# Latents before context, a first group of one chunk, and ranking in three parts: a change of order in a fused backbone kernel

## The chip, the core and the metric

One core of one Trainium2 chip runs the whole program. The core has TensorE (PE), VectorE (DVE), ScalarE (ACT), GpSimd (POOL) and SyncE (SP), each with its own instruction queue, and 16 DMA engines that all queues share. The time is that of the device, in microseconds, from the program's start to its end. Durations of single instructions come from one profiled execution.

## What is computed

One layer on 256 context tokens and 1024 latent tokens of width 1024, all in float32, cut to what matters here:

```
h    = rmsnorm(x) * (1 + sc1) + sh1             # modulation from silu(cond) @ w_mod
proj = h @ w_in                                 # u v zb q k rv rg_f rg_b gates
y_a  = gelu(u) * spatial_mix(layernorm(gelu(v)))  # inside 128-token chunks
y_b  = pool_mix(zb)                             # windows over the grid or the context
y_c  = retention(q, k, rv), forward and backward, chunk by chunk
x    = x + gt1 * ((ga*y_a + gb*y_b + gc*y_c) @ w_out)
h2   = rmsnorm(x) * (1 + sc2) + sh2
# PEER, for each token and each of 8 heads: top 16 of each of two score lists,
# top 16 of their 256 sums -> 16 experts of 16384
act  = gelu(u_tab[expert] . h2);  w = softmax(score) * act
x    = x + gt2 * sum(w * v_tab[expert])
y    = rmsnorm(x, final_g)
```

The context starts its retention from zero and its last states are an output. The latents start from `state_ret`, an input, so the two kinds of tokens need nothing of each other.

## The kernel before

The 1280 tokens are ten chunks of 128: chunks 0 and 1 are context, 2 to 9 latents. `Plan` writes down one list of events; each engine's code walks the same list and takes its part of each event, so the list is the order on every engine.

**The front.** `stage(0)` is the retention and pooling of the context, `stage(1)` that of the latents (`hq`, `hk`, `hv` project a head; `sA` and `sB` are a step of the scan over chunks; `z`, `pm`, `pw` pool). `group(k)` takes the chunks of `GROUPS[k]` through gates, mixing, output projection and second norm (`v u ga mix rg gc gb tr wo h2a h2b h2c`), and then through the ranking: `wq` projects the queries of a pair of heads, `top` picks the experts of one head on VectorE (two lists of 128, one of 256, indices into `idxR`), `gsm` is the softmax. The before-kernel's groups are (0, 1), (2, 3), (4, 5, 6), (7, 8, 9), its order stage 0, group 0, transposes of the latents, stage 1, groups 1 to 3.

**Weights.** All weights come in units of 2 MB into `ring`, two buffers. SyncE issues unit u + 1 at the first event of unit u, after the last tile of unit u - 1 is filled (`load_unit`). A group needs 20 units (16 for its body, 4 `wq`), whatever number of chunks it has; each unit gives one tile of 8 matmuls of 512 columns a chunk. The modulation is computed from 12 units: four `wmod` at the start and eight `late`, two a head, inside stage 0; their matmuls have only 2 columns.

**Rows.** A row of experts is 128 experts, one a partition: two for each of 64 tokens. A chunk has 128 tokens x 128 experts, so 128 rows, and the whole has 1280. For a row GpSimd issues one indirect DMA of 128 x 8 KB, 1.05 MB, into one of 8 `slots` (L824); VectorE multiplies and sums the first half with `h2R` (L1334); ScalarE makes the weights (L863, L864, L868); PE adds the second half, weighted, into two banks (L1076). In the list ScalarE's part of a row stands one row behind VectorE's, PE's three. Then the slot is free. `merge` deals the rows out between the front's events: those of a group go beside the work from its own first ranked pair to the next group's.

**Where it waits.** PE waits for `unit_in`, VectorE and ScalarE for the tile in PSUM. A row may be fetched once its pair of heads is ranked (`idx_done`), and 8 rows ahead of PE at most (`row_free`). SyncE walks its events in order too: among the loads of a group are inputs (`inb`, four buffers), for which it waits until VectorE has used the buffer (L771 to L774).

## Time and profile before

| | us |
|---|---|
| median of 3 runs | 5166.15 (5166.11 to 5167.98) |
| the profiled execution | 5165.88 |
| its span | 5164.3 |
| PE busy | 4033.5 (78%) |
| VectorE busy | 2746.2 (53%) |
| ScalarE busy | 1589.5 (31%) |
| GpSimd busy | 1572.7 (30%) |
| moved by DMA | 1683.17 MB, mean 326 GB/s |

The busy shares are means over stages with different limits, so the table of stages is the view to begin with. Its boundaries are the first evictions of each stage on ScalarE: stage 0 from 84.3 us, its pooling from 278.9, group 0 from 322.9, ranking 0 from 565.5, stage 1 from 861.8, its pooling from 1285.2, then group and ranking in turn, and from 4343.0 us on nothing but rows, the tail.

### The profile page before, as it was taken

How to read it: one execution, taken by the hardware profiler on the slowest of the kernel's cores; microseconds unless marked ns; L12 is line 12 of the kernel's file. 1: busy time of each engine (PE TensorE's matmuls, PEld its weight loads, DVE VectorE, ACT ScalarE, POOL GpSimd, SP SyncE). 2: the span in 40 equal slices, each digit the busy share in tenths (PEclk: the TensorE clock that was granted, in tenths of full speed). 3: DMA queues.
4: the chain of work that ended last, by engine and by line, in shares of the span. 5: the costliest groups of instructions: out<-in, count | busy, mean ns of one | idle time of the engine just before them, and what ended most of it. 6: DMA issues, size and time to landing. Idle time of an engine off the chain costs nothing. (4 is left out here: it accounts for less than half of the span.)

```text
span 5164.3 us, 45554 instructions
## 1 busy us (share of the span) xinstructions
PE 4033.5 (78%) x12653; PEld 1720.1 (33%) x12653; DVE 2746.2 (53%) x6701; ACT 1589.5 (31%) x4943; POOL 1572.7 (30%) x1306
## 2 busy tenths in 40 slices
PE   8999646999999975499986655899885555667666
PEld 8955313665444432134432111334331121111110
DVE  0012594344323448845448888454557897544444
ACT  1110134333212223332333433332343333333333
POOL 0000021222212223234333333344343333555454
PEclk9799867999999997699998877999997776666666
DMA  4454656677878887799998998999999977999998
GB/s 159 151 188 169 248 218 228 238 273 277 314 265 335 328 332 305 270 368 380 385 387 355 356 386 331 402 404 393 391 417 374 362 308 305 408 421 421 408 421 357
DMA packets 281741, 1683.17 MB, mean 326 GB/s; under 512 B 29008, under 2 KB 62864, under 8 KB 102800
## 3 DMA queue, kind: packets, MB, share of 16 engines
q0 software_dynamic: 184320, 1342.26, 65.8%
q1 hardware_dynamic: 89152, 314.60, 16.0%
q10 hardware_dynamic: 8016, 23.42, 1.4%
q8 instruction: 101, 1.65, 0.1%
q14 instruction: 152, 1.25, 0.1%
HBM read 1642.38 MB, written 37.78 MB: 325 GB/s over the span
## 5 line engine op out<-in xcount | busy, mean ns | idle before, releaser
L824 POOL DMA_INDIRECT slots<-in_peer,idxR x1280 | 1567.4, 1225 | 3541.0 <-PE ps L1076 2748.1
L1076 PE MATMUL ps<-slots,lhs 128*64 128x512 f32 x5120 | 1632.8, 756 | 993.9 <-ACT lhs L868 979.0
L1334 DVE CUSTOM_DVE_ANT_0 slots<-slots,h2R 128x1024 f32<-128x1024 f32 x1280 | 1530.3, 1224 | 855.5 <-issue 815.5
L1064 PE MATMUL ps<-ring,arena 128*128 128x512 f32 (+1 forms) x4700 | 1834.9, 546 | 38.6 <-DMA ring<-in_wq 18.8
L1064 PEld LDWEIGHTS ps<-ring,arena 128*128 128x128 f32 x4700 | 890.5, 193 | 1004.5 <-issue 936.3
L1076 PEld LDWEIGHTS ps<-slots,lhs 128*64 128x64 f32 x5120 | 341.0, 159 | 2142.5 <-ACT lhs L868 1752.5
L863 ACT ACTIVATE gelus<-dots 128x1 f32<-128x1 f32 x1280 | 255.9, 200 | 1656.9 <-DVE dots L1334 1644.2
L868 ACT ACTIVATE lhs<-fold,wgts 128x64 f32<-128x64 f32 x1280 | 445.2, 348 | 41.9
L864 ACT ACTIVATE wgts<-gelus,gsmR 128x1 f32<-128x1 f32 x1280 | 377.1, 295 | 42.1
L1064 PE MATMUL ps<-scond,ring 128*128 128x2 f32 x768 | 141.5, 322 | 18.5 <-ACT scond L838 18.5
L1064 PEld LDWEIGHTS ps<-scond,ring 128*128 128x128 f32 x768 | 141.9, 291 | 18.7 <-ACT scond L838 18.5
L1064 PE MATMUL ps<-arena,ring 128*128 128x512 f32 (+1 forms) x384 | 145.0, 533 | 1.4 <-ACT arena L939 1.4
L1022 ACT ACTIVATE tmp<-ps 128x512 f32<-128x512 f32 x60 | 35.8, 597 | 319.1 <-PE ps L1064 319.1
L1567 DVE SCALAR_TENSOR_TENSOR tmp<-tmp,ps 128x512 f32<-128x512 f32 x40 | 27.5, 687 | 197.4 <-ACT tmp L1027 197.4
L1334 DVE DVE_READ_ACCUMULATOR2_ANT dots<- 128x1 f32 x1280 | 104.5, 82 | 0.0
L1064 PEld LDWEIGHTS ps<-arena,ring 128*128 128x128 f32 x384 | 74.0, 196 | 71.9 <-issue 67.5
L1519 DVE TENSOR_TENSOR inb<-ps,inb 128x512 f32<-128x512 f32 x20 | 13.8, 691 | 152.1 <-PE ps L1064 145.9
L1545 DVE SCALAR_TENSOR_TENSOR arena<-tmp,arena 128x512 f32<-128x512 f32 x20 | 13.8, 692 | 146.5 <-ACT tmp L1022 146.5
L1046 ACT ACTIVATE arena<-ps 128x512 f32<-128x512 f32 x40 | 23.7, 592 | 217.5 <-PE ps L1064 217.4
L1027 ACT ACTIVATE tmp<-ps 128x512 f32<-128x512 f32 x40 | 23.9, 597 | 210.7 <-PE ps L1064 210.7
L863 ACT ACT_TABLE_LOAD x61 | 78.3, 1283 | 29.2 <-DVE dots L1334 28.1
L1603 DVE TENSOR_TENSOR arena<-ps,arena 128x512 f32<-128x512 f32 x20 | 13.8, 691 | 125.6 <-PE ps L1064 75.8
(173 smaller groups left out, 2304.7 us busy)
## 6 DMA issues: line engine op xcount, KB each, us to landing
ring<-in_whead SPq DMA_DIRECT2D x24, 2048.0 KB
ring<-in_wa SPq DMA_DIRECT2D x24, 2048.0 KB
ring<-in_wq SPq DMA_DIRECT2D x16, 2048.0 KB
slots<-in_peer,idxR POOLq DMA_INDIRECT x1280
ring<-in_wlate SPq DMA_DIRECT2D x16, 1024.0 KB
ring<-in_wgc SPq DMA_DIRECT2D x16, 1024.0 KB
ring<-in_wgb SPq DMA_DIRECT2D x8, 2048.0 KB
ring<-in_wout SPq DMA_DIRECT2D x8, 2048.0 KB
```

The lines of the kernel that those rows point to most:

```text
L824: g.indirect_dma_start(out=slots[:, R % SLOTS, :], out_offset=None, in_=a["peer"], in_offset=bass.IndirectOffsetOnAxis(ap=idxR[:, c % KEEP ...
L863: st.link(A_(gelus[:, n:n + 1], dots[:, n:n + 1], ACT.Gelu_apprx_tanh))
L864: st.link(A_(wgts[:, n:n + 1], gelus[:, n:n + 1], ACT.Copy, scale=gsmR[:, c % KEEP, g2, col:col + 1]))
L868: A_(lhs[:, n, :], fold[:, :], ACT.Copy, scale=wgts[:, n:n + 1]).then_inc(s["w_done"], 1)
L1022: A_(tmp[:, ev.x % TMPS, :], bank(t), ACT.Tanh, scale=0.5).then_inc(freed[t % BANKS], 1)
L1027: A_(tmp[:, ev.x % TMPS, :], bank(t), ACT.Tanh, scale=0.5).then_inc(s["gate_done"], 1)
L1046: A_(qp[:, m % 2, :], bank(t), ACT.Copy).then_inc(freed[t % BANKS], 1)
L1064: done = mm(out, lhsT, rhs, start=n == 0, stop=n == len(pairs) - 1)
L1076: done = mm(ps[j * HALF:(j + 1) * HALF, g2, :], lhs[:, R % LHS, :], slots[:, R % SLOTS, D + j * UW:D + (j + 1) * UW], start=start, stop=stop)
L1334: v.tensor_tensor_reduce(out=u, in0=u, in1=h2R[:, g2, :], scale=1.0, scalar=0.0, op0=ALU.mult, op1=ALU.add, accum_out=dots[:, R % LHS:R % ...
L1519: v.tensor_tensor(inb[:, y % 2, :].rearrange("p (c d) -> p c d", c=2), bank(t + n).rearrange("p (c d) -> p c d", c=2), scale, ALU.mult).th ...
L1567: v.scalar_tensor_tensor(out=gate, in0=gate, scalar=1.0, in1=bank(t), op0=ALU.add, op1=ALU.mult).then_inc(freed[t % BANKS], 1)
```

## The change

The order of the work, the groups and the ranking's grain change; what is computed stays. Line numbers in the new kernel are 8 to 19 higher.

- Groups are (2), (0, 1), (3, 4, 5), (6, 7), (8, 9): five, so 100 units of group weights where there were 80. Rows are counted by place p in this order, not by chunk.
- All five pairs of chunks of x are loaded, normalised and transposed at the start; x, the masks `m8` and the position `grid` lie in the row slots, since no row is there yet. The transposed context goes to memory and comes back (`cin`) after group 0.
- The order is stage 1 (with the eight `late` units), group 0, stage 0, groups 1 to 4. The first row waits for the masks and the transposed chunks to be out.
- `top` is three events, `topa` (the two lists), `topb` (the sums and their top 16), `topc` (indices, softmax), and rows may stand between them.

```diff
-GROUPS = ((0, 1), (2, 3), (4, 5, 6), (7, 8, 9))
+GROUPS = ((2,), (0, 1), (3, 4, 5), (6, 7), (8, 9))
+ORDER = tuple(c for cs in GROUPS for c in cs)
+FIRST = (1, 0)
...
-            if G_ == 0:
+            if G_ == FIRST[0]:
                 self.add("late", 1, ("late", 2 * h), j=2 * h, pe=9.8, dve=.2)
...
-        if 1 <= k < len(GROUPS) - 1:
+        if k == 0:
+            self.add("cin", g=1)
+        elif k < len(GROUPS) - 1:
             self.add("gin", g=k + 1)
             self.add("gln", g=k + 1)
...
-                    self.add("top", g=k, i=at, h=2 * pair + hd, j=hd, c=cs[i], z=4 * cs[0] + at,
-                             y=self.at["rank", k, at], act=.8 * (hd == 0), dve=10.0)
+                    for part in "abc":
+                        self.add("top" + part, g=k, i=at, h=2 * pair + hd, j=hd, c=cs[i], p=BASE[k] + i,
+                                 z=4 * BASE[k] + at, y=self.at["rank", k, at],
+                                 act=.8 * (hd == 0 and part == "c"), dve=3.3)
...
-        self.hs(0)
-        for u in range(4):
-            self.add("mod", 1, ("wmod", u), j=u, pe=9.8, dve=.2)
-        self.ht(0)
+        for p in (1, 2, 3, 4, 0):
+            self.hs(p)
+            if p < 4:
+                u = p - 1 if p else 3
+                self.add("mod", 1, ("wmod", u), j=u, pe=9.8, dve=.2)
+        for p in (1, 2, 3, 4, 0):
+            self.ht(p)
+        self.stage(1)
+        self.group(0)
         self.stage(0)
-        self.group(0)
-        self.hs(1)
-        self.hs(2)
...
-        self.stage(1)
         for k in range(1, len(GROUPS)):
             self.group(k)
...
+                elif k == "cin":
+                    sp.wait_ge(s["hT_out"], 16 * NC)
+                    for c in GROUPS[0]:
+                        sp.wait_ge(x1_out[c], 16)
+                    sp.wait_ge(s["h2_done"], BASE[1])
+                    for c in range(CC):
+                        sp.dma_start(hT[0][:, :, c * P:(c + 1) * P], hTd[c]).then_inc(s["hg_in"], 16)
...
+                if R == 0:
+                    pool.wait_ge(s["m8_out"], 16)
+                    pool.wait_ge(s["hT_out"], 16 * NC)
```

Three places in the built order. First PE, where the latents' retention of head 0 begins (`ps<-arena,ring` and `ps<-ring,arena` are projections, L1141 and L1147 a scan step's transposes and scores, `slots,lhs` a row). Before:

```order
149 L1064 MATMUL ps<-ring,arena 128x256 x16
150 L1076 MATMUL ps<-slots,lhs 64x512 x4
151 L1141 MATMUL ps<-ident,arena 128x128 x2
152 L1147 MATMUL ps<-arena 128x128 x2
153 L1141 MATMUL ps<-ident,arena 128x128 x2
154 L1147 MATMUL ps<-arena 128x128 x2
```

and now:

```order
4 L1073 MATMUL ps<-ring,arena 128x256 x64
5 L1152 MATMUL ps<-ident,arena 128x128 x2
6 L1158 MATMUL ps<-arena 128x128 x2
7 L1073 MATMUL ps<-scond,ring 128x2 x32
8 L1152 MATMUL ps<-ident,arena 128x128 x2
9 L1158 MATMUL ps<-arena 128x128 x2
```

The rows have gone from between the tiles, and a late unit, 32 matmuls of two columns, stands between the first and the second step.

Second PE in group 0, from the mixing to the transposes of the merged branches (L1064 with 512 columns: gates, with 256: the `gc` gates). Before:

```order
83 L1229 MATMUL ps<-arena,mix 128x256 x8
84 L1064 MATMUL ps<-ring,arena 128x512 x32
85 L1064 MATMUL ps<-ring,arena 128x256 x32
86 L1064 MATMUL ps<-ring,arena 128x512 x32
87 L1064 MATMUL ps<-ring,arena 128x256 x32
88 L1064 MATMUL ps<-ring,arena 128x512 x32
89 L1239 MATMUL ps<-ident,arena 128x128 x16
```

and now:

```order
261 L1240 MATMUL ps<-arena,mix 128x256 x4
262 L1073 MATMUL ps<-ring,arena 128x512 x16
263 L1073 MATMUL ps<-ring,arena 128x256 x16
264 L1073 MATMUL ps<-ring,arena 128x512 x16
265 L1073 MATMUL ps<-ring,arena 128x256 x16
266 L1073 MATMUL ps<-ring,arena 128x512 x16
267 L1250 MATMUL ps<-ident,arena 128x128 x8
```

The same units feed half the matmuls: 8 for a unit where there were 16.

Third VectorE, inside the ranking of one head (`cand` are the 256 sums, `nmax` ends the second part). Before, in ranking 2:

```order
2295 L1343 MAX_INDEX ti<-tv,rest 128x8
2296 L1354 CAST tf<-ti 128x32
2297 L1355 TENSOR_TENSOR cand<-tv 128x256
2298 L1339 MAX bv<-cand 128x8
2299 L1340 MAX_INDEX bp<-bv,cand 128x8
2300 L1341 MATCH_REPLACE cand<-bv,cand 128x256
2301 L1342 MAX bv<-cand 128x8
2302 L1343 MAX_INDEX bp<-bv,cand 128x8
2303 L1359 TENSOR_SCALAR nmax<-bv 128x1
2304 L1361 TENSOR_SCALAR ab<-bp 128x16
```

and now, in ranking 1 (`ISA`, two to a row, is the product with a row):

```order
1203 L1354 MAX_INDEX ti<-tv,rest 128x8
1204 L1345 ISA slots,dots<-slots,h2R 128x1024
1205 L1345 ISA dots 128x1
1206 L1368 CAST tf<-ti 128x32
1207 L1369 TENSOR_TENSOR cand<-tv 128x256
1208 L1350 MAX bv<-cand 128x8
1209 L1351 MAX_INDEX bp<-bv,cand 128x8
1210 L1352 MATCH_REPLACE cand<-bv,cand 128x256
1211 L1353 MAX bv<-cand 128x8
1212 L1354 MAX_INDEX bp<-bv,cand 128x8
1213 L1373 TENSOR_SCALAR nmax<-bv 128x1
1214 L1345 ISA slots,dots<-slots,h2R 128x1024
```

A row now stands at each of the two cuts inside a head's ranking.

In all, the order places the rows so (rows of experts beside each stage):

| stage | before | now |
|---|---|---|
| ranking 0 | 36 | 12 |
| transposes; the second of the two stages | 94 | 21 |
| its pooling | 50 | 11 |
| group 1, ranking 1 | 59, 75 | 65, 77 |
| group 2, ranking 2 | 139, 158 | 139, 198 |
| group 3, ranking 3 | 200, 151 | 189, 138 |
| group 4, ranking 4 | - | 133, 94 |
| after the front | 318 | 201 |

## Rows read from the trace of the kernel before

**Rows 1.** Stages: start:end, length, busy us (instructions) of PE, PEld, DVE, ACT, POOL; then clock, DMA share, GB/s.
```profile
84.30:278.90 194.60, 192.50 (x912) 173.68 (x911) 18.02 (x64) 22.16 (x70) 0.00 (x0) 0.73 0.41 151
...
322.90:565.50 242.60, 231.26 (x625) 117.84 (x624) 51.48 (x88) 27.70 (x46) 0.00 (x0) 0.97 0.49 181
565.50:861.80 296.30, 147.57 (x458) 60.53 (x458) 225.43 (x778) 102.37 (x255) 50.89 (x50) 0.70 0.63 230
861.80:1285.20 423.40, 420.36 (x1686) 253.90 (x1687) 155.92 (x329) 148.29 (x514) 95.64 (x85) 1.00 0.73 261
1285.20:1567.00 281.80, 277.42 (x774) 117.03 (x774) 73.17 (x121) 61.70 (x190) 49.52 (x50) 0.99 0.78 288
1567.00:1873.10 306.10, 293.80 (x863) 128.35 (x864) 123.43 (x212) 77.27 (x227) 73.96 (x59) 0.98 0.89 343
1873.10:2189.30 316.20, 170.82 (x515) 60.69 (x516) 251.38 (x818) 99.93 (x296) 80.05 (x75) 0.73 0.77 295
2189.30:2696.10 506.80, 492.00 (x1505) 207.98 (x1505) 248.84 (x427) 161.51 (x497) 187.55 (x139) 0.98 0.96 377
2696.10:3196.10 500.00, 295.47 (x962) 101.92 (x963) 429.86 (x1316) 185.19 (x577) 172.30 (x158) 0.78 0.91 359
3196.10:3838.20 642.10, 566.98 (x1746) 225.57 (x1746) 324.89 (x552) 216.75 (x686) 258.52 (x200) 0.96 0.98 397
3838.20:4343.00 504.80, 291.95 (x932) 99.40 (x932) 426.37 (x1307) 180.73 (x559) 165.46 (x153) 0.75 0.85 336
```

**Rows 2.** The tail, instructions of L1334 alone: VectorE busy (two instructions a row), clock, share, GB/s.
```profile
4343.00:5151.20 808.20, 392.21 (x636) 0.65 1.00 412
```

**Rows 3.** Part 3 of the page: DMA queue, packets, MB, share of 16 engines' span.
```profile
q0 software_dynamic: 184320, 1342.26, 65.8%
q1 hardware_dynamic: 89152, 314.60, 16.0%
```

**Rows 4.** Timeline of PE, modulation and the context stage: start us, us, what [idle before].
```profile
18.50 54.78 PE L1064 MATMUL ps<-scond,ring 128*128 128x2 f32 x256 [18.50 <-ACT scond L838]
...
109.99 11.03 PE L1064 MATMUL ps<-scond,ring 128*128 128x2 f32 x64
120.88 1.20 PE L1164 MATMUL ps<-arena,tmp 128*128 128x256 f32 x2
...
126.14 7.26 PE L1064 MATMUL ps<-arena,ring 128*128 128x256 f32 x32
```

**Rows 5.** The eviction of transposed x on ScalarE: durations in ns, min/median/max.
```profile
L939 ACT ACTIVATE arena<-ps,mod,s x40: 546/563/594, 74.3 to 854.4; 128x256 f32<-128x256 f32 x40
```

**Rows 6.** Timeline of PE in the latents' scan, head 0 (L1076 is a row of experts).
```profile
950.62 1.03 PE L1170 MATMUL ps<-arena,tmp 128*128 128x256 f32 x4
...
952.24 1.08 PE L1076 MATMUL ps<-slots,lhs 128*64 128x512 f32 x4
...
955.08 1.03 PE L1170 MATMUL ps<-arena,tmp 128*128 128x256 f32 x4
...
957.32 0.67 PE L1164 MATMUL ps<-arena,tmp 128*128 128x256 f32 x2 [1.21 <-DVEq L1500]
```

**Rows 7.** A weight unit: its issue on SyncE, and the tiles on PE that waited for it.
```profile
285.76 0.33 SPq L649 DMA_DIRECT2D ring<-in_wz  x1
...
293.97 14.00 PE L1064 MATMUL ps<-ring,arena 128*128 128x512 f32 x32 [0.20 <-DMA ring<-in_wz]
```

**Rows 8.** Timeline of VectorE in ranking 1: softmax; first instruction of a head; the row behind it.
```profile
1998.64 1.91 DVE L1391 TENSOR_SCALAR gsmR<-es,rsum 64x8 f32<-64x8 f32 x8
...
2004.03 0.29 DVE L1339 MAX8 tv<-ps 128x8 f32<-128x128 f32 x1
...
2013.94 1.23 DVE L1334 CUSTOM_DVE_ANT_0 slots<-slots,h2R 128x1024 f32<-128x1024 f32 x1
```

**Rows 9.** Waits of VectorE, ranking 0 and ranking 2: total us, times, longest.
```profile
DVE tv L1339 <- PE ps L1284: 28.5, 1, 28.5
...
DVE slots L1334 <- issue: 46.8, 26, 7.5
```

More of the change, by code:

```diff
@@ L49 @@
 STAGES = ((0, 1), tuple(range(CC, NC)))
-GROUPS = ((0, 1), (2, 3), (4, 5, 6), (7, 8, 9))
+GROUPS = ((2,), (0, 1), (3, 4, 5), (6, 7), (8, 9))
+ORDER = tuple(c for cs in GROUPS for c in cs)
+BASE = tuple(sum(len(cs) for cs in GROUPS[:k]) for k in range(len(GROUPS) + 1))
+FIRST = (1, 0)
 def box_matrix(n, w):
@@ L87, in mirrored, with of_latents, last_row, pair_number @@
     return it if r == 0 else n - 1 - it
+def of_latents(c):
+    return int(c >= CC)
 def row_of(R):
-    c, rr = divmod(R, ROWS)
+    p, rr = divmod(R, ROWS)
     pair, g, qq = rr // 32, rr // 16 % 2, rr % 16
-    return c, g, pair, pair * 16 + qq, 2 * pair + qq // 8
-def last_row(c, g):
-    return c * ROWS + 96 + 16 * g + 15
-def group_of(c):
-    return next(g for g, cs in enumerate(GROUPS) if c in cs)
-def pair_number(c, pair):
-    cs = GROUPS[group_of(c)]
-    return 4 * cs[0] + pair * len(cs) + c - cs[0]
+    return p, g, pair, pair * 16 + qq, 2 * pair + qq // 8
+def last_row(p, g):
+    return p * ROWS + 96 + 16 * g + 15
+def pair_number(p, pair):
+    k = next(k for k in range(len(GROUPS)) if p < BASE[k + 1])
+    return 4 * BASE[k] + pair * len(GROUPS[k]) + p - BASE[k]
+def gate_loads(p):
+    return 1 + sum(of_latents(ORDER[n]) != of_latents(ORDER[n - 1]) for n in range(1, p + 1))
 @dataclass
@@ L119 @@
     c: int = 0
+    p: int = 0
     t: int = -1
@@ L381, in merge @@
         wall = [max(ev.cost) for ev in self.front]
-        starts = [self.ready[cs[0], int(len(cs) > 2)] for cs in GROUPS] + [len(self.front)]
+        starts = [self.ready[BASE[k], int(len(cs) > 2)] for k, cs in enumerate(GROUPS)] + [len(self.front)]
         due = [0.0] * (len(self.front) + 1)
@@ L407, in row @@
         self.tail = self.tail[1:]
[L408 removed]
+        p = (R - PE_LAG) // ROWS
         for g in range(2):
[L410 to L411 removed]
+            if R >= PE_LAG and R - PE_LAG == last_row(p, g):
+                self.events.append(Event("ev", p=p, c=ORDER[p], j=g))
                 if g:
[L413 removed]
+                    self.tail = [Event(kind, p=p, c=ORDER[p]) for kind in ("fa", "fb", "fc")]
         if R == NR + PE_LAG - 1:
@@ L477, in build @@
         width = [len(cs) * P for cs in STAGES]
-        xin = view(0, 4 * D, "p (b c d) -> p b c d", b=2, c=2)
+        xin = [slots[:, p, :].rearrange("p (c d) -> p c d", c=2) for p in range(NC // 2)]
+        m8 = slots[:, 5, :].rearrange("p (h v) -> p h v", h=HEADS)
+        grid = slots[:, 6, 0:UW].rearrange("p (v n) -> p v n", v=4)
+        early = slots[:, 7, :].rearrange("p (k t) -> p k t", k=KD)
         hT = [view(4 * D, KD * w, "p (k t) -> p k t", k=KD) for w in width]
@@ L594, in build @@
         unit_in = [sem(f"unit_in_{b}") for b in range(2)]
-        x_in = [sem(f"x_in_{b}") for b in range(2)]
+        x_in = [sem(f"x_in_{b}") for b in range(5)]
         x1_out = [sem(f"x1_out_{c}") for c in range(NC)]
@@ L617, in unit_count, with before, scans_by @@
             return 16 * sum(transfers(n) for n in range(u % 2, u + 1, 2))
-        def gates_before(k):
-            n = sum(len(cs) for cs in GROUPS[:k])
-            return 8 * n, 8 * n, n
-        OUT_O = [sum(32 for z in range(32 + 8) if z % INS == b) for b in range(INS)]
+        def before(G_, ctx_count, lat_count):
+            return 0 if G_ == FIRST[0] else (ctx_count, lat_count)[FIRST[0]]
+        def scans_by(G_, h=HEADS):
+            return before(G_, HEADS * CC, HEADS * (NC - CC)) + len(STAGES[G_]) * h
+        last_rank = at["rank", 0, 4 * len(GROUPS[0]) - 1]
         block = ctx.enter_context(nc.Block())
@@ L681, in _ @@
                         sp.wait_ge(s["m8_out"], 16)
-                    for r in range(2):
-                        sp.dma_start(S[:, r, 0, :], a["state"][r, ev.h]).then_inc(s["state_in"], 16)
-                    sp.dma_start(m8h, m8d[ev.h]).then_inc(s["m8_in"], 16)
+                        sp.dma_start(m8h, m8d[ev.h]).then_inc(s["m8_in"], 16)
                 elif k == "sB":
@@ L1072, in row @@
                 pe.wait_ge(s["w_done"], R + 1)
-                if start and c:
-                    pe.wait_ge(acc_free[g2], c)
+                if start and p:
+                    pe.wait_ge(acc_free[g2], p)
                 for j in range(2):
@@ L1380, in rank, with softmax @@
                 done.then_inc(s["idx_done"], 1)
-                dve.wait_ge(s["idx_done"], 2 * ev.z + hd + 1)
-            def softmax(z, c, pair):
+                dve.wait_ge(s["idx_done"], 2 * ev.z + ev.j + 1)
+            def softmax(z, p, pair):
                 b = z % 2
```

344 lines of the change are left out of this document (164 added, 180 removed).

## Prediction

> **What bounds the kernel now.** Read the stage table first [rows 1]: one line per stage, with the busy time of each engine, the granted clock and what the DMA engines did. POOL's count is the number of rows of experts fetched in that stage, one instruction each. Three regimes show. Before 565 us no row moves, and the DMA engines are 41 to 49% busy. From 862 to 2189 us rows come, but sparsely: PE is full in the latent retention and pooling stages (420 of 423 us, 277 of 282), VectorE in the ranking. From 2189 us on the fetches bind: in the last group DMA is at 0.98 with PE at 567 of 642 us, and in the tail a row costs 808.2 / 318 = 2.54 us (636 instructions, two a row) at 412 GB/s [rows 2]. So the end is set by when rows begin, plus the DMA work, plus the time in which the DMA engines idle after that. The queue rows price a fetched row at 65.8% of 5164 us / 1280 = 2.655 us, and a MB of the weights' queue at 16.0% / 314.6 = 2.63 us [rows 3].
>
> **The start.** PE begins at 18.5 us and the four modulation units take 54.8 us [rows 4]; that stays. Five pairs of chunks are then transposed in a row instead of one; ScalarE evicts each of 20 tiles with two instructions of 0.563 us [rows 5], which is slower than PE: 20 x 1.15 = 23 us. Stage 1 begins at 18.5 + 54.8 + 23 = about 98 us. The 4 MB of x more go beside 8 MB of modulation weights in 55 us (12.4 MB x 2.63 = 33 us), and cost nothing unless they hold up the second modulation unit (bound: 4 x 2.63 = 11 us).
>
> **Latent retention, now without rows and with the late units.** Before: 423.4 us with 85 rows. A row on PE takes about 1.0 us here (the 1.08 us row of [rows 6]), so without rows 338 us. But a row also filled a wait: one pair of scan steps lasts 950.62 to 955.08 = 4.46 us with its row, 3.46 without, and where no row stands PE waits 1.21 us for VectorE's state, of which the next step's transposes (0.8 us) cover most. I take 0.4 us for 28 pairs, 11 us (bounds 0 and 28 x 1.21 = 34). The eight late units come in from the context stage: about 11.0 us each, 109.99 to 120.88 [rows 4], and the granted clock is at half behind them: the step at 120.88 to 126.14 takes 5.3 us where a warm one, without transposes, takes 3.46 - 0.8 = 2.7 [rows 6]. Per head that is 22 us, plus about 3 us on the steps behind the first and 2.5 us behind the second: 110 us. The second covers a state wait (-5); the pack at the end adds 4. Sum 338 + 11 + 110 - 5 + 4 = 458 us.
> The pooling stage: 281.8 less 50 rows x 0.95 = 235 us.
>
> **A first group of one chunk.** Before, with two chunks and no rows, 242.6 us [rows 1]: each of 16 weight units feeds two tiles, 14.0 us (the PE row of [rows 7]). Now it feeds one, 7.0. A unit's transfer starts when the unit before the last is done, so it must land within 7 us; the row at 285.76 was needed at 293.97, 8.2 us later, and PE waited for it [rows 7]. So a unit takes 8.2 us, not 7.1. In the four units of the retention gates SyncE first waits for VectorE to free an input buffer, with the next unit's load queued behind that in the code's order. The second tile covered that; with one tile a unit, a tanh and four VectorE instructions after the tile hold the load back, an estimated 2.4 us each (bounds 0 and 7.0, a whole tile): +10 us. 12 (the first unit, behind 1.5 MB of norm gains and keys) + 12 x 8.3 + 13 + 10 for the two output units + 18 for the norm chain, which now has nothing beside it, + 10 = 163 us. Bounds: 126, half of 242.6 plus the chain, and 200.
> Ranking it: VectorE needs 2013.94 - 2004.03 = 9.9 us a head and about 2 us of softmax (1.91 and a reciprocal) a pair of heads [rows 8], 22 us a pair; its first wait is 28.5 us [rows 9]. 28 + 4 x 22 + 12 rows x 1.15 = 130 us.
>
> **The context, now beside rows.** Its stage loses the late units: four heads of about 14.2 us of tiles and 8 us of steps, 20 rows, 5 us of exposed state waits: 112 us; pooling 44 + 11 x 0.95 = 54. Group 1 has 65 rows where it had 60: 306 + 5 = 311. Ranking has 77 for 75: 316.
>
> **Edits at no cost.** Inputs, masks and the position grids now lie in the row slots, so GpSimd's first fetch waits for the masks and all ten transposed chunks to be out: those left some 300 us earlier. SyncE's new reload of the context (1 MB) waits for the first group's norms, with the ranking's second weight unit queued behind it; the 28 us before VectorE's first ranking hold that (3 us if not). Two more loads of the gate row wait on ScalarE for a finished chunk: as the two before.
>
> **Where rows bind.** The build's order gives each stage its number of rows.
> Group 2, three chunks, 139 rows: as before, PE-bound (492 of 507 us), 503. Ranking 2 goes from 158 rows to 198. VectorE: 24 x 9.9 + 12 x 2.1 + 198 x 1.15 + 16 = 507. DMA: 198 x 2.655 + 33 = 559. The second is later, and the cut of the ranking in thirds should let it be: 560.
> Group 3, two chunks, 189 rows: PE needs 240 + 189 x 0.95 = 420; DMA 189 x 2.655 + 41.5 MB x 2.63 = 611, and the last group before ran 1% under such a sum: 605. Ranking 3, 138 rows: DMA 366 + 30 = 396, VectorE 352: 395. Group 4, 133 rows: 353 + 109 = 462: 457. Ranking 4, 94 rows: VectorE 16 x 9.9 + 17 + 108 + 10 = 293 and a slow start: 320. Tail: 201 x 2.54 + 13 = 524.
>
> **The sum.** 98 + 458 + 235 = 791; + 163 + 130 = 1084; + 112 + 54 + 311 + 316 = 1877, against 2189: 312 ahead, but with 186 rows done, not 314. + 503 + 560 + 605 + 395 + 457 + 320 + 524 = 5241 us of span. With the 1.6 us outside the span, 5243, or +1.5% on 5166 (the profiled run is 0.3 us under the median, nothing here).
> The same by the other road: the fifth group adds 20 units, 41.9 MB, 110 us of DMA time, and 10 more for its small loads. Rows begin about 390 us later (954 against 566); the DMA work left behind that point is about the same, since the latents' loads have gone ahead of it. After it the DMA engines idled some 540 us before (each line of [rows 1]: length by one less its share). To break even they may idle 390 less, some 150. My stages still idle about 250: in the context stages, group 1 and rankings 0, 1 and 4.
>
> **A rule to weigh.** The tail moves 412 GB/s and group 3 397 [rows 1, 2]. The Trainium skill, DMA: Bandwidth & Descriptors, section Where 436 GB/s comes from, says that HBM to SBUF binds near 358 GB/s a core. By that an added group's 41.9 MB would be 117 us and not 110, and a row 2.93 us; the trace disagrees, with 2.54.
>
> **Rivals.**
> 1. The queue of fetches never starves: with the ranking cut in thirds, every stage from ranking 1 on runs at the longer of VectorE's plain sum and the tail's pace. Before, ranking 2 had 46.8 us of short waits for rows [rows 9] at a DMA share of 0.91. For it: the waits are there, and a head no longer holds VectorE for 9.9 us. Against: the two groups at 0.96 and 0.98 had no such blocks and still ran behind the tail's pace. Price: ranking 1 274 (-42), ranking 2 534 (-26), group 3 584 (-21), ranking 3 379 (-16), group 4 442 (-15), ranking 4 290 (-30): -150, 5093. It decides from about -90 on: faster than before. Chance 0.2.
> 2. The clock falls in the one-chunk group and in the scan steps behind the late units. At half clock a tile takes 14.1 us: 16 x (14.1 - 8.2) = 94 us, and the 28 pairs at 7 instead of 3.9 us another 87. Against: within 6 us of steps the clock was back, and group 0 had 0.97. One half of it, 5334, is the upper case. Chance 0.15. The Trainium skill, TensorE: Matmul & The Clock Gate, section HAM oscillation, has a loop that waits for each weight slice cool down in every pass; there the wait was longer than the matmuls, here it is 1 us against 7.
> 3. The late units cost nothing here and the single-chunk group runs at PE's pace (126 us): 458 - 70 and 163 - 37, so 5136, faster. Chance 0.05.
> 4. About even, 5156 to 5176, by half of rival 1. Chance 0.05.
>
> **How the numbers follow.** My forecast, 5243, has 0.55 with 5180 to 5310 around it; rival 1 0.2, rival 2 0.15, the others 0.05 each. Under 0.2% (10 us) no measurement of this kernel can tell a change. Faster is rivals 1 and 3, 0.25; same 0.05; slower 0.7. The range, 5110 to 5345, leaves out somewhat more than half of rival 1 and the far half of rival 2, 0.19 in all.
>
> **What would show it.** Right: the first row near 960 us (first product of a row about 990); the latent stage near 460 us with the clock at half behind each late unit; 8 to 9 us a unit in the one-chunk group; a DMA share of 0.95 or more from ranking 2 to group 4; 201 rows in the tail. Wrong: a share of 0.9 or more already in ranking 1, or a latent stage under 400 us, would make it faster; a second DMA idle stretch in rankings 2 and 3 would make it slower.

## The result, and the profile after

The changed kernel takes 5229.45 us in the median of 4 runs (5227.28 to 5230.89), the kernel before beside it 5166.13 (4 runs, 5154.0 to 5167.98): a ratio of 1.0117, 95% interval 1.0099 to 1.0135. It is slower, as forecast, and 14 us under the forecast of 5243. The profiled execution took 5228.15 us, its span is 5226.4.

The table of stages of the changed kernel, with the columns of [rows 1] (start:end, length, busy us and instructions of PE, PEld, DVE, ACT, POOL, clock, DMA share, GB/s). In order: latents' retention, pooling, group 0 (one chunk), ranking 0, context's retention, then from 1209.6 group 1, ranking 1 and so on, and the tail:

```profile
99.90:545.30 445.40, 430.12 (x1857) 334.82 (x1856) 57.69 (x178) 83.30 (x258) 0.00 (x0) 0.90 0.25 89
545.30:768.00 222.70, 219.11 (x572) 107.97 (x571) 11.07 (x16) 20.40 (x34) 0.00 (x0) 1.00 0.31 115
768.00:924.40 156.40, 127.00 (x312) 62.20 (x312) 26.11 (x45) 16.03 (x25) 0.00 (x0) 0.91 0.71 263
924.40:1051.00 126.60, 60.50 (x183) 27.49 (x184) 95.04 (x356) 27.51 (x68) 21.94 (x19) 0.66 0.65 232
1051.00:1156.00 105.00, 102.70 (x453) 69.84 (x453) 45.50 (x101) 38.22 (x132) 23.55 (x19) 1.00 0.84 302
...
1209.60:1524.90 315.30, 300.48 (x886) 131.02 (x888) 131.12 (x225) 82.36 (x245) 83.42 (x65) 0.98 0.91 354
1524.90:1831.40 306.50, 185.10 (x540) 61.68 (x540) 253.57 (x820) 102.83 (x303) 93.24 (x78) 0.73 0.83 313
1831.40:2331.60 500.20, 484.17 (x1486) 205.41 (x1488) 248.53 (x428) 161.29 (x497) 186.71 (x139) 0.99 0.96 381
2331.60:2926.80 595.20, 380.50 (x1132) 113.78 (x1132) 484.84 (x1407) 221.43 (x705) 227.69 (x199) 0.74 0.93 375
2926.80:3501.20 574.40, 469.28 (x1383) 167.80 (x1384) 285.35 (x478) 191.79 (x623) 226.24 (x189) 0.89 1.01 416
3501.20:3939.40 438.20, 268.20 (x780) 77.93 (x780) 332.39 (x951) 153.47 (x488) 153.69 (x139) 0.72 0.94 371
3939.40:4375.20 435.80, 380.21 (x1159) 150.28 (x1160) 217.28 (x368) 143.99 (x455) 168.44 (x133) 0.95 1.01 412
4375.20:4708.10 332.90, 206.89 (x593) 62.66 (x592) 277.67 (x859) 117.67 (x355) 116.42 (x96) 0.69 0.87 334
4708.10:5213.50 505.40, 337.45 (x804) 54.36 (x804) 255.84 (x417) 173.53 (x609) 270.85 (x194) 0.66 0.99 409
```

Three things are to be seen. Until 768 us the DMA engines are at 0.25 and 0.31: the latents alone do not feed them. The groups at 2926.8 and 3939.4 us run at 1.01, as full as the tail, where the last group before had 0.98 [rows 1]. And the rankings 2, 3 and 4, at 0.93, 0.94 and 0.87, do not. (The share counts the packets that start in a stretch with their whole duration, so it can pass 1 a little.)

The DMA queues, with the columns of [rows 3]: the weights' queue has 46.1 MB more, the rows' queue the same bytes.

```profile
q0 software_dynamic: 184320, 1342.26, 64.1%
q1 hardware_dynamic: 99744, 360.74, 18.0%
```

**One account for all kernels.** The span is the time to the first packet of a fetched row, plus the DMA time of all packets behind that point (the sum of their durations over 16 engines), plus the idle rest. Worked out from each profiled execution's packets, in us:

| kernel | first fetch | DMA work after | idle after | span |
|---|---|---|---|---|
| before | 597 | 4028 | 539 | 5164 |
| changed | 962 | 3998 | 267 | 5226 |
| changed, four groups | 1042 | 3879 | 235 | 5157 |
| changed, a head ranked in one event | 955 | 3992 | 313 | 5260 |
| before, ranking in thirds | 599 | 4040 | 503 | 5141 |
| the same, five groups | 601 | 4133 | 518 | 5252 |
| changed, whole wq | 953 | 3990 | 263 | 5206 |
| changed, no hole | 962 | 4005 | 257 | 5225 |
| changed, no hole, whole wq | 958 | 3995 | 249 | 5202 |
| changed, even dealing | 963 | 3982 | 252 | 5197 |
| changed, PE two places behind | 964 | 4033 | 430 | 5427 |
| before, thirds, whole wq | 597 | 4038 | 493 | 5128 |
| before, thirds, whole wq, even | 599 | 4026 | 457 | 5083 |
| changed, four groups, whole wq, even | 1040 | 3865 | 194 | 5098 |

The change starts the rows 365 us later, leaves 30 us less DMA work behind that point, and takes 272 us out of the idle time: 365 - 30 - 272 = +63 us, with the rounding. The middle term is no fixed quantity: the same bytes take more DMA time where the engines are less full, as shown at the end, so part of what a kernel saves there is a cheaper MB and not a MB less.

### The profile page after: what moved, and what is told of

It reads as the page before. It is cut to its first block and busy times, and to the rows that moved or that the text cites. A ratio compares the mean times of both kernels' runs of the same rounds, so it can differ in the third digit from the quotient of the medians.

```text
span 5226.4 us, 45640 instructions
## 1 busy us (share of the span) xinstructions
PE 4083.0 (78%) x12653; PEld 1722.9 (33%) x12653; DVE 2747.9 (53%) x6703; ACT 1595.6 (31%) x4940; POOL 1587.9 (30%) x1306
## 5 line engine op out<-in xcount | busy, mean ns | idle before, releaser
L1085 PE MATMUL ps<-slots,lhs 128*64 128x512 f32 x5120 | 1656.0, 763 | 974.2 <-ACT lhs L879 949.8
L1073 PE MATMUL ps<-ring,arena 128*128 128x512 f32 (+1 forms) x4700 | 1870.7, 555 | 93.2 <-DMA ring<-in_wq 55.2
L1073 PEld LDWEIGHTS ps<-ring,arena 128*128 128x128 f32 x4700 | 908.2, 197 | 1086.7 <-issue 954.8
L1498 DVE TENSOR_TENSOR tmp<-ps,slots 128x256 f32<-128x256 f32 x32 | 13.4, 420 | 166.1 <-PE ps L1158 166.1
L1053 ACT ACTIVATE arena<-ps 128x512 f32<-128x512 f32 x40 | 23.9, 597 | 233.8 <-PE ps L1073 233.8
L1512 DVE SCALAR_TENSOR_TENSOR arena<-arena,gch,ps 128x256 f32<-128x256 f32 x80 | 34.9, 477 | 92.4 <-PE ps L1181 92.4
L1034 ACT ACTIVATE tmp<-ps 128x512 f32<-128x512 f32 x40 | 23.9, 597 | 187.2 <-PE ps L1073 187.2
```

The costliest lines, as they stand in the source:

```text
L1034: A_(tmp[:, ev.x % TMPS, :], bank(t), ACT.Tanh, scale=0.5).then_inc(s["gate_done"], 1)
L1073: done = mm(out, lhsT, rhs, start=n == 0, stop=n == len(pairs) - 1)
L1085: done = mm(ps[j * HALF:(j + 1) * HALF, g2, :], lhs[:, R % LHS, :], slots[:, R % SLOTS, D + j * UW:D + (j + 1) * UW], start=start, stop=stop)
L1512: st.step(v.scalar_tensor_tensor(out=S[:, r, 1 - b, :], in0=S[:, r, b, :], scalar=gch[:, n:n + 1], in1=bank(t + 1)[:, r * DV:(r + 1) * DV] ...
```

## The experiments

Ahead of each result stands what was expected of the run. Its rival accounts are called A, B and C, and the same letters are used in the text behind it. Lengths of stages are those of the profiled execution.

### The parts of the change: four groups, and the ranking in one event

Two parts are undone, each alone. The four groups also undo the first group of one chunk.

```diff
-GROUPS = ((2,), (0, 1), (3, 4, 5), (6, 7), (8, 9))
+GROUPS = ((2, 3), (0, 1), (4, 5, 6), (7, 8, 9))
```

> The changed kernel with four groups, (2, 3), (0, 1), (4, 5, 6), (7, 8, 9): latents still first, ranking still in thirds, but no fifth group and a first group of two chunks. Theory A (the fifth group's 42 MB of weights are what the change costs, a later start of the rows is paid back by denser stages after it): group 0 takes about 243 us, rows begin near 1040 us, and the stages then give 5125 us, under both kernels. Rival B (a later start of the rows costs one for one, since the fetches bind to the end): 5229 - 110 for the weights + 155 for the later start = 5275 us.

Measured: 5156.6 us (10 runs), ratio 0.9985 [0.9969, 1.0001]. That is 73 us under the changed kernel and no different from before. B falls. A's direction holds, but its gain is 30 us too large, and that this kernel would come in under the one before is not shown. In the account: the rows begin 80 us later without the small first group, the DMA work is 119 less, the idle time 32 less. So in this order the fifth group costs 119 + 32 us, and gets 80 of it back by an earlier first row.

```diff
-                    for part in "abc":
-                        self.add("top" + part, ..., dve=3.3)
+                    self.add("topc", ..., dve=9.9)
```

> The changed kernel with the ranking of a head in one piece on VectorE again (the three events are one, same total cost in the plan, same rows beside each stage). Theory A (the thirds keep the fetch queue fed in the rankings): rankings 2 and 3 get 10 to 20 us longer each, 5250 to 5270 us. Rival B (8 slots of rows cover a head's 9.9 us anyway): 5229 us, within 5.

Measured: 5267.67 us, ratio 1.0201 [1.0163, 1.0239], 38 us over the changed kernel. This is A's range, and B falls. The idle time goes from 267 to 313; ranking 2 takes 619 us instead of 595, ranking 3 449 instead of 438. The thirds are worth 38 us here.

### The thirds alone, in the kernel before

`top` becomes `topa`, `topb`, `topc`, with the same instructions; groups and order stay as before.

> The kernel before with only the cut of the ranking in thirds added. Theory A: rankings 2 and 3 lose part of their 47 and 55 us of short waits, 5125 to 5145 us. Rival B: 5166 us, within 5: the rankings are bound by VectorE's sum, and the waits only move.

Measured: 5134.62 us (10 runs), ratio 0.9933 [0.9909, 0.9958]: 30 us gained, and faster than both kernels. A's range holds, B's falls. The idle time falls from 539 to 503. But not where A had it: ranking 1 goes from 321 to 304 us (from first eviction to first eviction; [rows 1] puts its end 4 us earlier) and the latents' pooling from 282 to 275, while ranking 2 takes 507 and stays near its 500. Its line, and that of ranking 3 (0.85 before [rows 1]):

```profile
2669.80:3177.30 507.50, 329.89 (x970) 103.38 (x970) 429.44 (x1316) 185.20 (x577) 181.63 (x158) 0.72 0.90 356
3816.90:4318.70 501.80, 317.65 (x929) 97.29 (x928) 424.78 (x1305) 181.14 (x555) 178.46 (x152) 0.71 0.87 341
```

With these runs and the result the whole difference is told, from the medians: thirds -30; latents first, with four groups and thirds on both sides, 5156.6 - 5134.6 = +22; the fifth group 5229.5 - 5156.6 = +73. The sum is +65 on 5164.5, the median of the kernel before beside these three.

### The query weights in whole pieces

The `wq` units are read in pieces of 2 KB a partition and row. Laid out on the host like the other weights, a unit is one piece of 16 KB a partition.

```diff
-                    sp.dma_start(unit(u), a["wq"].rearrange("k p n -> p k n")[:, :, n * UW:(n + 1) * UW]
-                                 ).then_inc(done, 16)
+                    sp.dma_start(dst, a["wq"][n]).then_inc(done, 16)
```

> The changed kernel with the four query weight units stored as the other units are, 16 KB a partition in one piece instead of eight pieces of 2 KB. Theory A (the pieces make the load slow beside the fetches, and PE's waits for it of 14.8, 3.2, 24.3 and 6.7 us at the start of rankings 1 to 4 hold up the rows behind it): most of these waits go, 5190 to 5205 us. Rival B (a load beside full fetch queues takes its share whatever its pieces): waits and time as they were, 5229 us, within 5.

Measured: 5208.19 us, ratio 1.0081 [1.0053, 1.0109]: 21 us less, 3 us short of A's range. PE's waits for a `wq` unit in rankings 0 to 4 fall from 6.2, 14.8, 3.2, 24.3 and 6.7 us to 3.1, 8.9, 0, 19.1 and 0: 24 of 55 us go, where A had most of them going. In the account the rows begin 9 us earlier, with 8 us less DMA work and 3 less idle time; 3 of the 9 lie in the latents' retention, which the edit leaves as it was. By stages it is spread (ranking 0 -6, ranking 1 -5, ranking 3 -7).

What it does not do is land the second unit of ranking 3 in time. In the changed kernel SyncE issues it at 3513.26 us (the issue of the norm gains ahead of it lasts 17.77 us itself), and PE waits 24.27 us for it. Timelines of SyncE and PE (start us, us, what, idle before it):

```profile
3488.15 1.44 SPq L735 DMA_DIRECT2D arena<-hT_scratch  x2
3495.45 17.77 SPq L746 DMA_DIRECT2D arena<-in_lng  x1
3513.26 22.67 SPq L651 DMA_DIRECT2D ring<-in_wq  x2
```

```profile
3526.69 1.98 PE L1085 MATMUL ps<-slots,lhs 128*64 128x512 f32 x4 [0.76 <-ACT lhs L879]
3552.93 7.63 PE L1073 MATMUL ps<-ring,arena 128*128 128x512 f32 x12 [24.27 <-DMA ring<-in_wq]
```

With whole pieces it is issued at 3501.97, and PE still waits:

```profile
3536.06 9.01 PE L1072 MATMUL ps<-ring,arena 128*128 128x512 f32 x16 [19.08 <-DMA ring<-in_wq]
```

So it took 39.7 and 34.1 us from issue to use, where a unit in a quiet stage took 8.2 [rows 7]. The DMA view tells what lies ahead of it. Queues from 3495 to 3530 us of the changed kernel, with packets, MB and share:

```profile
q0 software_dynamic: 1839, 13.37, 92.6%
q1 hardware_dynamic: 1839, 0.93, 9.5%
```

The rows' queue and the weights' queue move the same number of packets: they take turns one for one. SyncE's are 512 bytes in this stretch, since the line at 3488.15 reloads the next group's two transposed chunks, 1 MB in pieces of 128 floats; the rows' are 8 KB, with some of 4 bytes between them, 7.3 KB in the mean. So the reload holds SyncE's queue for some 40 us for its 1 MB, and the norm gains (44.6 us from issue to landing) and the `wq` unit stand behind it. In the packets of the trace the unit's own pieces start only at about 3536 us. The Trainium skill, DMA: Bandwidth & Descriptors, section Queues, rings and completion order, says that an engine goes round the queues that have work, a packet at a time, a packet being several descriptors; the trace agrees as to the turns, with 1839 records against 1839. Making the unit's own pieces larger can do little against that: it took 5 us off the wait. A reload in larger pieces, or issued behind the unit, was not tried; the cause of this one wait is read from the trace and not shown by a run. While PE stands, it frees no slot, and the fetches stop after it: 0.76 in the 50 us from 3550.

```profile
3549.90:3598.60 48.70, 37.52 (x124) 14.16 (x124) 14.92 (x34) 13.96 (x49) 16.68 (x16) 0.82 0.76 304
```

### A hole in the dealing of rows

In ranking 2 the planner of the changed kernel has dealt out all rows of the pairs ranked so far; three heads are ranked with no row between them, and 21 rows stand in a row behind. Three stretches of 50 us there, in the changed kernel:

```profile
2728.40:2778.00 49.60, 28.91 (x83) 6.77 (x81) 42.48 (x122) 18.85 (x61) 19.00 (x17) 0.69 1.00 418
2778.00:2827.60 49.60, 15.13 (x56) 4.53 (x56) 43.41 (x150) 13.26 (x43) 15.34 (x14) 0.66 0.56 224
2827.60:2877.20 49.60, 28.29 (x70) 4.80 (x68) 33.03 (x77) 14.45 (x52) 25.21 (x21) 0.69 1.01 404
```

The edit deals rows in two straight stretches, 96 up to the fourth ranked pair of the group's first chunk and the rest behind it:

```diff
+            if len(cs) > 2:
+                m = self.ready[BASE[k], 3]
+                left, spent = sum(wall[m:b]), 0.0
+                for n in range(a, m):
+                    spent += wall[n]
+                    due[n + 1] = BASE[k] * ROWS + 96 * spent / sum(wall[a:m])
+                spent = 0.0
+                for n in range(m, b):
+                    spent += wall[n]
+                    due[n + 1] = BASE[k] * ROWS + 96 + (rows - 96) * spent / left
```

> The changed kernel with one edit to the planner: in the group of three chunks the rows up to the fourth ranked pair of its first chunk are dealt out at 96 for that stretch, the rest behind it. In the changed kernel's order three heads are ranked there with no row between them and 21 rows stand in a row behind; in the trace that is the 50 us of ranking 2 with a DMA share of 0.56 (2778 to 2828 us). Theory A (part of what ranking 2 took beyond its forecast, 595 against 560, is that hole, about 0.44 x 50 = 22 us of idle DMA engines that nothing gives back, since all behind it is bound by the fetches): ranking 2, with 178 rows where it had 198, takes about 525 (20 rows x 2.55 = 51 less, and 20 of the hole), group 3 takes 15 x 2.65 = 40 more, ranking 3 ten more; the whole 5205 to 5213, a ratio of 1.009 to the kernel before, and the DMA engines idle about 245 where they idled 267. Rival B (ranking 2 is long because VectorE's chain and the rows' chain take turns, and a hole is only where the wait happens to lie): 5225 to 5235.

Measured: 5223.08 us, ratio 1.0098 [1.0074, 1.0121], 6 us less. The hole is gone, the same place now has a share of 0.95:

```profile
2769.00:2819.00 50.00, 32.01 (x82) 7.33 (x80) 47.50 (x144) 18.48 (x60) 23.13 (x18) 0.60 0.95 366
```

Ranking 2 fell to 540.4 us (forecast 525), and group 3 and ranking 3 grew by 43 and 9. Of 22 us of idle time in the hole 10 were saved in all (267 to 257), and 7 of DMA work came on top. The idle time of ranking 2 itself falls by the same 10 us (39 to 29), so the other 12 came back within that ranking. The number lies in neither range. Theory A has the place right and the worth wrong by a factor of three to four (the four runs spread over 15 us, so 6 is uncertain by as much as its size); B's number was the nearer.

### The best of the first edits, in the order of before

> The kernel before with the ranking in thirds and the query weights in pieces of 16 KB. Thirds alone measured 5134.6 beside 5164.5, the whole pieces measured -21 us in the changed kernel with its five groups. Theory A (the gain is DMA work: 16 to 20 wq units of 2.1 MB, cheaper by 0.24 us a MB, some 8 us, and what PE waits for such a unit beside full fetches): with 16 such units, two of the four groups' beside full fetches, it gains 12 to 18 us: 5117 to 5123, ratio 0.992 to 0.991 to the kernel before. Rival B (in this order the first units of a ranking land in time, so nothing is to be had): 5130 to 5138.

Measured: 5128.44 us (5 runs), ratio 0.992 [0.9886, 0.9953], on a chip where the kernel before has 5165.6. Against thirds alone (0.9933) it is 6 us in the median and inside the two intervals: the whole pieces are worth less here, between A and B, and the runs don't settle it.

### The fifth group alone, context first

```diff
-GROUPS = ((0, 1), (2, 3), (4, 5, 6), (7, 8, 9))
+GROUPS = ((0, 1), (2,), (3, 4, 5), (6, 7), (8, 9))
```

> The kernel before with the ranking in thirds and groups (0, 1), (2), (3, 4, 5), (6, 7), (8, 9): the fifth group alone, context first. It has the same hole in ranking 2 as the changed kernel. Theory A (a group costs its 42 MB of DMA, 120 us, less what these fill of idle time; the whole change was thirds -30, latents first +22, fifth group +73): 5134.6 + 73 = 5208, within 15 us, ratio 1.006 to 1.011. Rival B (the fifth group's price comes from the latents standing first, with no row beside the one-chunk group; here 33 rows lie beside it and some of the load is free): 5150 to 5175. Rival C (with rows from 600 us on nothing idles that could take the load): 5240 to 5260.

Measured: 5248.47 us, ratio 1.0148 [1.0122, 1.0174]: 114 us over thirds alone. C holds, A and B fall. With the rows starting at 600 us in both, the account shows +93 of DMA work and +15 of idle time; nothing comes back through an earlier first row, where latents first got 80 us back. Groups and rankings of one chunk (202.5 and 160.8 us, at 1587.7 and 1790.2) stand at shares of 0.93 and 0.72, and the group of three behind them, with 82 rows, at 0.78:

```profile
1587.70:1790.20 202.50, 156.67 (x447) 69.10 (x448) 68.88 (x119) 43.09 (x125) 42.57 (x33) 0.89 0.93 375
1790.20:1951.00 160.80, 84.12 (x236) 29.40 (x237) 114.69 (x390) 45.57 (x127) 32.92 (x30) 0.68 0.72 270
1951.00:2393.90 442.90, 431.07 (x1260) 188.85 (x1260) 178.47 (x306) 109.12 (x318) 102.90 (x82) 0.99 0.78 294
```

So latents first costs 22 us with four groups, and with five it gains 19 by the medians (5248.5 against 5229.5), though there the intervals of the two ratios overlap. The two parts of the change are not additive: the fifth group costs 114 us context first and 73 latents first, by the account because the small first group brings an earlier first row only in the second.

### Both repairs in the changed kernel

> The changed kernel with both edits, the dealing of rows and the query weights in whole pieces. If both are savings of DMA time on the same bound they add: 5229 - 21 - 20 = 5188, ratio 1.0045 to the kernel before. If both take away the same wait (the first wq unit of ranking 3, PE's 24 us, and its rows behind it), they don't: about 5200.

Measured: 5204.48 us, ratio 1.0071 [1.005, 1.0092]. 25 us less than the changed kernel; the single gains were 21 and 6, so they add as far as the runs can tell. The number is also near the 5200 of the second account, but that one had both edits take away the same wait: in ranking 3 PE still waits 15.8 us for the `wq` unit, 23.9 without the whole pieces and 19.1 with them alone. The 5188 was 16 us off, 14 of it the worth of the hole (20 forecast, 6 measured).

### Rows dealt out evenly within a ranking

What was open was why rankings 2 and 3 took 595 and 438 us where I had 560 and 395. In the list a pair of heads reads: seven rows beside the `wq` tile, then two heads of three thirds with some five rows between them each. The edit gives the `wq` event's weight to the thirds that follow it; a stage keeps its rows.

```diff
         wall = [max(ev.cost) for ev in self.front]
+        for n, ev in enumerate(self.front):
+            if ev.kind == "wq" and ev.i >= RANK_LAG:
+                tops = [m for m in range(n + 1, min(n + 7, len(wall))) if self.front[m].kind[:3] == "top"]
+                for m in tops:
+                    wall[m] += wall[n] / len(tops)
+                wall[n] = 0.0
```

> The changed kernel, rows dealt out evenly between the thirds of the ranking instead of some between heads and four to seven in a row beside each wq tile; every stage keeps its number of rows to within three. What is disputed: why rankings 2 and 3 took 595 and 438 us where the larger of VectorE's sum and the DMA sum is 552 and 392. Theory A (within a pair of heads the two take turns: in the lump of seven rows VectorE waits for the fetches, in the heads, 9.9 us each with 4 to 5 rows of 1.15 us, the fetches wait for VectorE, so the stage takes the sum of the larger of each part and not the larger sum): evened out, ranking 2 takes 565 to 575, ranking 3 410 to 418, ranking 1 about 300; the whole 5175 to 5195, ratio 1.002 to 1.006. Theory B (the eight slots, four or so rows in flight, carry the fetches over a lump of that size, and what is lost comes from the chain VectorE, ScalarE, PE that frees a slot three rows later): no change, 5220 to 5235.

Measured: 5198.68 us, ratio 1.0058 [1.004, 1.0075]: 31 us less, 4 us above A's range and far under B's. By stages A is at most half right. Ranking 3 goes from 438.2 to 425.7 us, half of the way to A's 410 to 418, with its share at 0.95. Ranking 1 stays at 306.3 where A had 300. Ranking 2 stays too: 602 with two rows more, and its hole is still there.

```profile
2319.00:2921.00 602.00, 387.83 (x1142) 115.50 (x1142) 490.15 (x1414) 223.17 (x710) 230.32 (x201) 0.75 0.94 379
...
3495.10:3920.80 425.70, 265.71 (x774) 78.14 (x776) 330.00 (x948) 152.62 (x482) 153.33 (x137) 0.73 0.95 378
2757.00:2807.00 50.00, 16.15 (x54) 5.47 (x56) 43.31 (x149) 13.74 (x44) 14.91 (x15) 0.62 0.56 220
```

The rest of the gain is spread: what lies before group 2 -9, group 2 -3, ranking 4 -4, two rows fewer in the tail -6. In the account it is 15 of idle time and 16 of DMA work.

The rival was that a slot is freed too late. There PE's part of a row comes one place earlier:

```diff
-ACT_LAG, PE_LAG = 1, 3
+ACT_LAG, PE_LAG = 1, 2
```

> The changed kernel with PE's part of a row two places behind VectorE's in the list instead of three. Theory B (rankings are long because a slot is freed late: it holds a row through fetch, VectorE and three places more): with two places one more row can be in flight at a time, the DMA share in rankings 1 to 4 goes up from 0.83, 0.93, 0.94, 0.87, and the whole comes to 5185 to 5205. Theory A (VectorE's and the fetches' turns): 5225 to 5235 or slower, since PE now waits for ScalarE's weights of a row that VectorE has only just finished, and the groups' tiles stand queued behind.

Measured: 5410.84 us, ratio 1.0467 [1.0449, 1.0486]. B falls, on both counts. Rankings 1 to 3 take 311, 618 and 440 us, so the earlier slot gives them nothing; and the groups take what A feared, and far more than it priced. Group 2 is 598.5 us with its 139 rows, where it had 500.2, and group 4 488.6 where it had 435.8:

```profile
1856.30:2454.80 598.50, 519.64 (x1494) 205.89 (x1496) 247.82 (x425) 161.75 (x497) 182.08 (x139) 0.95 0.82 316
```

Waits of PE in that stage (waited for, us in total, times, longest), with two places and then with three:

```profile
PE ps L1085 <- ACT lhs L879: 78.1, 73, 7.6
```

```profile
PE ps L1085 <- ACT lhs L879: 10.7, 8, 3.7
```

So 67 of the 98 us are this wait. The rest is PE's busy time, 520 us instead of 484, at a granted clock of 0.95 instead of 0.99. Three places are what hides ScalarE's weights of a row from PE.

### The best version, and the order alone

Thirds, whole `wq` pieces and the even dealing in the kernel before:

> The kernel before with the ranking in thirds, whole query pieces and the even dealing: 5128 without the last. DMA engines idle 493 us there after the first fetch, some 75 of it in rankings 1 to 3. Theory A: 20 to 35 us less, 5093 to 5108, ratio about 0.987. Theory B: 5125 to 5132.

Measured: 5078.34 us (5068.35 to 5084.22), ratio 0.9819 [0.9799, 0.984]: 88 us faster than before, and 50 under the version without the even dealing, more than A's 20 to 35; B falls. The kernel that differs by this edit alone is the one with thirds and whole pieces. It had 498.4 and 502.3 us in rankings 2 and 3, and now they take 484.6 and 480.3: 36 of the 50 us. The share goes from 0.92 and 0.87 to 0.94 and 0.90. Before the edit and after it:

```profile
2665.40:3163.80 498.40, 322.79 (x970) 99.87 (x972) 428.71 (x1316) 185.79 (x577) 180.59 (x158) 0.75 0.92 362
3802.70:4305.00 502.30, 319.81 (x928) 97.49 (x926) 426.26 (x1308) 180.33 (x556) 180.56 (x152) 0.71 0.87 340
```

```profile
2664.30:3148.90 484.60, 330.85 (x971) 102.24 (x972) 430.31 (x1318) 187.48 (x578) 174.95 (x158) 0.75 0.94 374
...
3784.20:4264.50 480.30, 313.03 (x924) 97.50 (x922) 425.68 (x1305) 179.98 (x553) 168.36 (x151) 0.73 0.90 353
```

And the changed order with the same three edits and four groups:

> The changed kernel with four groups, whole query pieces and the even dealing: against the context-first kernel with the same (5078 us, ratio 0.982) it differs by the order alone. Theory A (with four groups latents first costs some 22 us: rows begin 440 us later, the DMA engines idle less by about 270, and 160 us of DMA work lie ahead of the first row instead of behind it): 5157 - 21 - 40 = 5096, ratio 0.985 to 0.989. Theory B (evened out, the DMA-bound stages idle less, so the later start costs more and the idle saved is less): 5115 to 5130. Theory C (latents first is the better order once rankings no longer idle): under 5070.

Measured: 5092.67 us, ratio 0.9873 [0.9856, 0.9889]: A, by 3 us. Against the version above the rows begin 441 us later, 161 us of DMA work have gone ahead of them, 263 of idle time are saved: +17, where the spans differ by 16. The ratios give 28 us (0.9873 - 0.9819, with some 10 us on either side of each). So with four groups the order costs some 15 to 30 us; B and C fall. It is the same account as without the two edits (+443, -161, -268).

## Why the prediction was right, point by point

The forecast was 5243 and the measured time 5229. The mechanism held: a later first row and about as much DMA work behind it, not made up for by less idle time. That the sum came within 14 us is luck in part. Rankings 2 to 4 took 91 us more than forecast, groups 3 and 4 took 52 less, and everything before group 1 took 40 less.

| stage | forecast | measured |
|---|---|---|
| start | 98 | 99.9 |
| latents' retention, pooling | 458, 235 | 445.4, 222.7 |
| group 0, ranking 0 | 163, 130 | 156.4, 126.6 |
| context, pooling | 112, 54 | 105.0, 53.6 |
| group 1, ranking 1 | 311, 316 | 315.3, 306.5 |
| group 2, ranking 2 | 503, 560 | 500.2, 595.2 |
| group 3, ranking 3 | 605, 395 | 574.4, 438.2 |
| group 4, ranking 4 | 457, 320 | 435.8, 332.9 |
| tail and end | 524 | 518.3 |

- **The account at the end of the sum** was right in its shape: rows some 390 us later (measured 365), about the same DMA work behind it (4028, measured 3998), some 250 us of idle time against 267. Its own terms give 390 - 290 = +100 where the sum has +77; measured is 365 - 30 - 272 = +63. That 954 stands so close to the 962 of the table is luck. 954 is the end of group 0 in the sum, as 566 was before, and group 0 ended at 924.4; the first fetch was issued 35 us behind that, at 959.8, when the first experts were picked. The fifth group's 110 + 10 us of DMA time is what the four-group run shows (119); context first it was 93.
- **Latents without rows, with late units: 13 us too long.** The eight late units take 81.0 us (10.1 each) where I took 88, PE waits 13.2 us for states where I had 11, and the scan's matmuls in the three lines behind a late unit take 127.8 us where the same view of before has 110.6: 17 us more, with the granted clock at 0.5 behind the late units, where I had 22 for it. Rival 3, in which the late units cost nothing, falls with that. Two rows of PE by form in that stage (count, busy us, mean ns, idle before):

```profile
L1073 PE MATMUL ps<-scond,ring 128*128 128x2 f32 x512 | 81.0, 295 | 0.0
L1175 PE MATMUL ps<-arena,tmp 128*128 128x256 f32 x128 | 47.9, 461 | 13.2 <-DVEq L1518 13.2
```

- **The pooling: 12 us too long.** 50 rows leaving took 59 us with them, 1.18 a row where I had 0.95.
- **Group 0 at a unit's pace** held: 156 us, where PE's pace was 126. The 8.2 us a unit from [rows 7] carried over: the tiles of its first six units start at 773.97 to 822.08 us, 8.0 each; of the 10 us for the held-back loads of the retention gates 6.9 show. Rival 2 came in small part: the clock stood at 0.91, at half in five short stretches of 27 us in all, four of them at a wait of PE of 3.4 to 7.0 us. PE by form in group 0:

```profile
L1073 PE MATMUL ps<-ring,arena 128*128 128x512 f32 x224 | 104.9, 625 | 13.7 <-DMA ring<-in_wa 7.3 <-DMA ring<-in_wout 2.2 <-DMA ring<-in_wgb 1.6
L1073 PE MATMUL ps<-ring,arena 128*128 128x256 f32 x64 | 17.7, 446 | 6.9 <-DMA ring<-in_wgc 6.9
```

- **Groups 3 and 4: forecast 31 and 21 us too long, a mis-sized term.** I priced a row at 2.655 us, its mean over the run. Where the engines are full the bytes are cheaper: 1.01 / 416 is 2.43 us a MB in group 3, 1.00 / 412 the same in the tail of before, but 0.83 / 313 = 2.65 in ranking 1. [Rows 1, 2] had both prices. It is not the mix of packets: the rows' own packets of 8 KB take 317 ns in the mean in group 3 and in the tail, and 342 ns in ranking 1. Rival 1's 584 and 442 were nearer here. (The 416 GB/s also stand against the 358 that the Trainium skill, DMA: Bandwidth & Descriptors, section Where 436 GB/s comes from, gives a core, as the tail's 412 did. That section has it as half of what two cores share; here one core ran.)
- **Rankings 2 and 3: forecast 35 and 43 us too short.** The step that failed is "the second is later, and the cut of the ranking in thirds should let it be". I took the larger of two sums over a whole stage, and so put the idle time of the DMA engines there at nothing. It was 39 and 28 us, though [rows 1] had ranking 2 before at a share of 0.91. The larger has to be taken part by part: in the lump of seven rows the fetches are the slower, in the heads VectorE is, and with a hole neither works for the other. The even dealing shows it in part: ranking 3 of the changed kernel gets 12 of its 43 us back, and the two rankings of the best version 14 and 22; for ranking 2 of the changed kernel, evening the lumps alone changed nothing, and closing the hole alone gave a few us in all. Both together in the changed kernel were not run, so what each is worth there, and what the rest of the two excesses is, stays open. In ranking 3 the late `wq` unit comes on top, with a DMA share of 0.76 in the 50 us around it.
- **Rival 1** (the queue never starves) was half right, in the groups; its rankings were the furthest off (534 and 379 against 595 and 438).
- **The two parts of the change** are where the prediction was blind: it did not say that the thirds alone would gain (-30), nor that latents first and the small group hang together.
- **The signs.** Of those named for "right", these came: the first product of a row at 987.4 us, the latent stage at 445, 8.0 us a unit, 201 rows in the tail. A DMA share of 0.95 from ranking 2 on did not (0.93, 0.94 and 0.87 in the rankings). Of those for "wrong", the idle stretch in ranking 2 came, the hole, and the rest of the sum hid it.

## What to carry to other kernels

Where one engine or queue binds from some point on, do one account for the whole: time to its first work, its work behind that, its idle time; and a part of a change that raises the second by some 100 us has to show which idle time it fills. Within a stage, never take the larger of two sums if the list puts the two kinds of work in lumps longer than the buffers between them: take the larger lump by lump, or deal the work evenly, which here gained 31 and 50 us, where the new order of stages cost 22 us with four groups. Split a change into its parts before judging it: of the three here only the thirds were worth keeping.

## What the runs showed of the hardware that I had not expected

- Beside full indirect fetches SyncE's queue gets one packet for each packet of theirs: 1839 for 1839 in 35 us with 512 bytes in its own, and 175 for 175 in the 4 us from 3540 us with 2 KB in them. A reload in 512-byte pieces moved 0.93 MB in that time, and held back the 2 MB unit behind it, which was needed 39.7 us after its issue and not 8.2.
- The DMA time of a MB depends on how full the engines are: 2.43 us at a share of 1.01, 2.65 at 0.83, by the lines above, and a row's 8 KB packet took 317 ns in the one and 342 ns in the other.
- One place less between VectorE's and PE's part of a row costs 181 us, most of it in the groups (group 2 +98, group 4 +53), where a wait of PE for ScalarE (67 us more of it in group 2) holds the tiles queued behind it.
